# Clearing the sums of the modulation in five pieces, behind the split of h

## The chip, the cores and the metric

The kernel runs on one core of one Trainium2 chip. The metric is the device time of one execution in microseconds (us), taken as the median of several runs. All data is 32-bit floating point.

## What is computed

The reference passes 256 positions of 1024 channels through three layers. Each layer has two halves, a mixer (attention in the first two layers, a convolution module in the third) and a feed-forward part, so there are six stages, s = 0 to 5. Each half has this form:

```python
mod = c_act @ ada_w[i] + ada_b[i]          # 6 x 1024 numbers for each layer
sh, sc, g = ...                            # three of the six for each half
h = rms_norm(x, g_pre) * (1.0 + sc) + sh
x = x + g * rms_norm(mixer_or_ffn(h), g_post)
```

The modulation `mod` is a product of one vector with a 1024 x 6144 matrix in each layer. It does not depend on x, so a layer's modulation can be worked out while an earlier stage runs.

## The kernel before

Every weight matrix comes from memory in units of 128 x 1024 (512 KB) into `raw`, issued by SyncE in an order written out by hand. ScalarE rounds a unit to its high part `whi` (L835), VectorE forms the low part `wlo = raw - whi` (L1129), and TensorE multiplies three times (high by high, high by low, low by high: `col_product`, L474, and `row_product`, L487). The input h of a stage is split in the same way into `h_hi` and `h_lo`.

A feed-forward stage (`gated`) has 22 steps (i, j). A step has two column products of 24 matmuls each and one row product of 12 (`down`). VectorE makes `act32` (L1433) and its low part `a_lo` (L1440) for each `down`.

**The modulation.** `acc` (128 x 6144) holds partial sums of one layer's modulation. `acc_init` on GpSimd clears a range of its columns and then loads the bias into row 0. VectorE adds one 128 x 512 product after another (`gemv_step`, L1141), spread over the steps of a stage; before the first of a cleared range it waits for the bias (`gemv_start`). TensorE sums over the partitions at the stage's end. In stages 1 and 3, columns 0 to 5120 are cleared for the next layer by one memset (L388), once TensorE has read what the old layer left there; the first two iterations of the stage still add into columns 5120 to 6144, which belong to the old layer. In stages 2 and 4 the last 1024 columns are cleared. `gemv_start(s + 2)` stands on VectorE in front of iteration 1 of stages 1 and 3, and the first product into the cleared columns comes in iteration 2.

**The entry of a stage.** When a stage has ended, for each half t of the 256 positions: VectorE writes the new x (L1238), ScalarE squares it (L846), GpSimd raises the mean to the power -1/2 (L428), VectorE scales x into `xs` (L1177), and TensorE transposes `xs` into `work` (L536, 8 transposes for each half). Then VectorE and ScalarE apply scale and shift to the transposed blocks (L1184, L899), ScalarE rounds them to `h_hi` (L904), and VectorE subtracts for `h_lo` (L1189, four instructions, each of which raises `hlo` by one). The first `col_product` of the stage starts at the first `h_lo`.

GpSimd runs through its list in order. In stages 1 and 3 the list is: the two powers L428, then `acc_init`, then the powers of the stage's end (`rstd_y`).

Of the kernel before, what the change touches and what calls it, by code (L numbers as in the profile page):

```python
# [26 lines left out]
D = 1024  # L27
# [32 lines left out]
def build(nc, x, c, rel_bias, ada_w, ada_b, norm_g, moba_w_qkv, moba_w_o, diff_w_qkv, diff_w_o,  # L60
# [4 lines left out]
    with ExitStack() as ctx:  # L65
        def sb(name, shape, dt=F32):
            return ctx.enter_context(nc.sbuf_tensor(name, shape, dt))

        def sem(name):
            return ctx.enter_context(nc.semaphore(name))  # L70
# [8 lines left out]
        acc = sb("acc", [P, 6 * D])  # L79
# [60 lines left out]
        for bank, g0, g1 in ((1, 1, 4), (2, 4, 6)):  # L140
            for g in range(g0, g1):
                at = sum(PAR_ROWS[g0:g])
# [25 lines left out]
        acc_zero, acc_bias = sem("acc_zero"), [sem(f"acc_bias{n}") for n in range(1, 7)]  # L168
# [10 lines left out]
        hT, h32v, h32a, hhi, hlo = sem("hT"), sem("h32v"), sem("h32a"), sem("h_hi_done"), sem("h_lo_done")  # L179
# [26 lines left out]
        def need(eng, s, v):  # L206

            if not (isinstance(v, int) and v <= 0):
                eng.wait_ge(s, v)
# [170 lines left out]
        @block.gpsimd  # L380
        def _(pool):
            def row(src):

                return bass.AP(src.tensor, src.offset, [[0, P], [1, D]])

            def acc_init(n, layer, lo_c, hi_c):

                pool.memset(acc[:, lo_c:hi_c], 0.0).then_inc(acc_zero, 1)  # L388
                pool.wait_ge(acc_zero, n)
                bias = ada_b[layer:layer + 1, lo_c:hi_c] if layer < 2 else mod_b_2[0:1, lo_c:hi_c]  # L390
                pool.dma_start(acc[0:1, lo_c:hi_c], bias).then_inc(acc_bias[n - 1], 16)

            def gains(layer):
                need(pool, x_ready, 4 * layer)
                post = ((norm_g[layer, 1], norm_g[layer, 3]) if layer < 2
                        else (norm_post_mix_2[0], norm_post_ffn_2[0]))
                for g, src in zip((Ga, Gf), post):
                    pool.dma_start(g[:], row(src)).then_inc(gain_loaded, 16)
                if layer == 2:
                    pool.dma_start(b2row, a_pw2_b_2[0:1, :]).then_inc(b2_loaded, 16)  # L400

            def rstd_y(s, t):

                n, c = 2 * s + t, slice(t, t + 1)
                pool.wait_ge(ssy_done, 2 * n + 1)
                pool.tensor_scalar(msy[:, c], ssy[:, 2 * t:2 * t + 1], EPS, None, ALU.add).then_inc(msy_done, 1)  # L406
                pool.wait_ge(ssy_done, 2 * n + 2)
                pool.wait_ge(msy_done, n + 1)
                pool.tensor_tensor(msy2[:, c], msy[:, c], ssy[:, 2 * t + 1:2 * t + 2], ALU.add).then_inc(msy2_done, 1)
                pool.wait_ge(msy2_done, n + 1)  # L410
                pool.tensor_tensor(rsy[:, c], msy2[:, c], mhalf, ALU.pow).then_inc(rsy_done, 1)

            acc_init(1, 0, 0, 2 * D)
            pool.memset(ident[:], 0.0).then_inc(id_zero, 1)
            pool.wait_ge(id_zero, 1)
            pool.affine_select(out=ident[:], in_=ident[:], compare_op=ALU.not_equal, fill=1.0, base=0,
                               pattern=[[-1, P]], channel_multiplier=1).then_inc(consts, 1)
            pool.memset(ones[:], 1.0).then_inc(consts, 1)
            pool.memset(mhalf, -0.5).then_inc(consts, 1)
            pool.memset(eps2, 2 * EPS).then_inc(consts, 1)  # L420
            pool.memset(xt_eps[:, :, D:D + 1], (D * EPS) ** 0.5).then_inc(consts, 1)
            pool.memset(lneps, LN_EPS).then_inc(consts, 1)
            acc_init(2, 0, 2 * D, 6 * D)
            pool.wait_ge(consts, 6)
            for s in range(LAST + 1):
                for t in range(TT):
                    pool.wait_ge(ssx_done, 2 * s + t + 1)
                    pool.tensor_tensor(rsx[:, t:t + 1], ssx[:, t:t + 1], mhalf, ALU.pow).then_inc(rsx_done, 1)  # L428
                if s in (2, 4):
                    pool.wait_ge(mod_gf, s // 2)  # L430
                    acc_init(s + 2, s // 2, 5 * D, 6 * D)
                    gains(s // 2)
                elif s in (1, 3):
                    pool.wait_ge(mod_ga, s // 2 + 1)
                    pool.wait_ge(mod_cols, s + 1)
                    acc_init(s + 2, s // 2 + 1, 0, 5 * D)
                if s == 0:
                    pool.wait_ge(rel_row, 1)
                    pool.dma_start(rel_small, relrow).then_inc(rel_stored, 16)
                    pool.wait_ge(rel_stored, 16)  # L440
                    pool.wait_ge(ld[3], 16)
                    for lo_c, hi_c in ((0, 2 * P), (2 * P, 3 * P)):
                        src = bass.AP(rel_small.tensor, rel_small.offset + 1, [[1, P], [REL, H], [1, hi_c - lo_c]])
                        pool.dma_start(head_bias[:, :, lo_c:hi_c], src).then_inc(bias_loaded, 16)
                    gains(0)
                if s == 2:
                    def head_rstd(i):
                        for at in range(2 * TT):
                            t = at % TT
                            pool.wait_ge(oss, i * 4 + at + 1)  # L450
                            pool.tensor_tensor(mso[:, t:t + 1], sso[:, t:t + 1], eps2, ALU.add).then_inc(oms, 1)
                            pool.wait_ge(oms, i * 4 + at + 1)
                            pool.tensor_tensor(rso[:, t:t + 1], mso[:, t:t + 1], mhalf, ALU.pow)\
                                .then_inc(ors, 1)
                    with pool.Fori(0, NI_A) as i:
                        head_rstd(i)
                if s == 4:
                    pool.wait_ge(lms_done, 1)
                    pool.tensor_tensor(ln_rs, ln_ms, mhalf.broadcast_to([P, TT]), ALU.pow).then_inc(lrs_done, 1)
                for t in range(TT):  # L460
                    rstd_y(s, t)
# [663 lines left out]
        def _(dve):  # L1125
# [29 lines left out]
            def gemv_start(n):  # L1155
                dve.wait_ge(acc_bias[n - 1], 16)
# [213 lines left out]
            def gated(s):  # L1370
# [70 lines left out]
                                      ALU.subtract).then_inc(alo, 1)  # L1441

                def both(i, more):
                    if isinstance(i, int) and i == 1 and s < 5:
                        gemv_start(s + 2)
                    step(i, 0, more)
                    step(i, 1, more)

                gemv_start(s + 1)
                sweep(dve, 4 if s == 5 else 2, NI_F, s, both)  # L1450
                gate_f(s)

# [168 lines left out]
```

## Time and profile before

| | |
|---|---|
| median of 3 runs | 1054.37 us |
| lowest and highest run | 1051.28, 1055.65 us |
| span of the profiled execution | 1056.5 us |
| TensorE matmul busy | 981.8 us, 93% |
| VectorE busy | 853.2 us, 81% |
| ScalarE busy | 543.3 us, 51% |
| GpSimd busy | 68.9 us, 7% |
| mean granted TensorE clock | 0.953 of full |

The profiled execution is one execution of its own; the profile gives its span, from the first to the last instruction, and no separate time. The span is 2.1 us above the median of the runs. PE is TensorE, PEld its weight loads, DVE VectorE, ACT ScalarE, POOL GpSimd, SP SyncE. Stage 1 enters at about 153 us, stage 2 at 359, stage 3 at 497, stage 4 at 701 and stage 5 at 846.

### The profile page before, as it was taken

The page shows a single profiled execution, that of the slowest core. Times are in us where ns is not written, and L with a number is a line of the kernel's source. Part 1 is how long each engine was busy: PE and PEld are TensorE (multiplying, and loading weights), DVE is VectorE, ACT ScalarE, POOL GpSimd, SP SyncE. Part 2 cuts the span into 40 slices and gives each one's busy share as a digit, 9 for nine tenths or more (in the row PEclk, how much of TensorE's full clock was granted, in tenths as well). Part 3 has the DMA queues.
Part 4 walks back from the last instruction along what each step waited for, and adds up shares of the span by engine and source line. Part 5 has one row for each costly group of instructions (what it writes and reads, how often), then busy time and mean ns, then how long its engine had stood idle before and what let it go on. Part 6 is the DMA issues. An engine that isn't in the chain of part 4 may idle for free.

```text
span 1056.5 us, 19816 instructions
## 1 busy us (share of the span) xinstructions
PE 981.8 (93%) x6740; PEld 902.7 (85%) x6740; DVE 853.2 (81%) x1354; ACT 543.3 (51%) x1013; POOL 68.9 (7%) x114
## 2 busy tenths in 40 slices
PE   3899997999999998998799999989998989999997
PEld 2899976999999787996699999979996789999995
DVE  6779987888878786776888878879998789987875
ACT  2464444444444464664444444449997455555542
POOL 3100012000000201112200000020000010000001
PEclk9999996999999898998799999989998979999999
DMA  9999971999999766561299999993230448666540
GB/s 339 325 329 321 327 228 49 338 315 313 306 307 319 221 198 177 158 203 40 62 338 315 307 309 315 311 281 108 81 120 0 129 132 280 215 185 190 181 120 40
DMA packets 259077, 233.39 MB, mean 221 GB/s; under 512 B 7513, under 2 KB 208986, under 8 KB 259034
## 3 DMA queue, kind: packets, MB, share of 16 engines
q1 hardware_dynamic: 256256, 226.52, 70.4%
q0 software_dynamic: 1536, 4.81, 1.4%
q10 hardware_dynamic: 1242, 1.51, 0.4%
q8 instruction: 24, 0.39, 0.2%
q14 instruction: 19, 0.16, 0.0%
HBM read 231.75 MB, written 1.06 MB: 220 GB/s over the span
## 4 chain that ended last, share of the span: by engine, by line
PE 78%; DVE 11%; issue 4%; ACT 3%; DMA 2%; POOL 1%; DVEq 0%; POOLq 0%; ACTq 0%
PE work L474 45%; PE Y L487 23%; PE work L647 4%; DVE mix L1506 2%; DVE wlo L1129 2%; PE work L536 1%; DVE xs L1177 1%; DMA ada_raw<-in_ada_w 1%; PE Y L750 1%; DVE acc L1141 1%; POOL small L428 1%; DVE mix L1232 1%; PE Y L547 1%; ACT whi L835 1%; ACT xs L923 1%
## 5 line engine op out<-in xcount | busy, mean ns | idle before, releaser
L1129 DVE TENSOR_TENSOR wlo<-raw,whi 128x1024 fp32r<-128x1024 f32 x286 | 347.0, 1221 | 95.2 <-ACT whi L835 94.2
L474 PE MATMUL work<-h_hi,whi 128*128 128x256 f32 x1440 | 410.0, 285 | 11.7 <-DVE h_lo L1189 11.7
L474 PE MATMUL work<-h_lo,whi 128*128 128x256 f32 x1440 | 407.0, 283 | 0.0
L474 PE MATMUL work<-h_hi,wlo 128*128 128x256 f32 x1440 | 407.0, 283 | 0.0
L835 ACT ACTIVATE whi<-raw 128x1024 fp32r<-128x1024 f32 x286 | 298.4, 1055 | 135.9 <-PE work L474 66.9
L474 PEld LDWEIGHTS work<-h_hi,whi 128*128 128x128 f32 x1440 | 276.0, 192 | 17.0 <-issue 13.7
L474 PEld LDWEIGHTS work<-h_lo,whi 128*128 128x128 f32 x1440 | 275.6, 191 | 3.1
L474 PEld LDWEIGHTS work<-h_hi,wlo 128*128 128x128 f32 x1440 | 276.1, 192 | 0.0
L1141 DVE SCALAR_TENSOR_TENSOR acc<-ada_raw,csil,acc 128x512 f32 (+1 forms) x256 | 191.0, 746 | 4.0 <-DMA ada_raw<-in_ada_w 1.7
L487 PE MATMUL Y<-whi,ab_hi 128*128 128x512 f32 x328 | 107.8, 410 | 1.9 <-DVE ab_lo L1249 1.9
L487 PE MATMUL Y<-wlo,ab_hi 128*128 128x512 f32 x328 | 105.2, 402 | 0.0
L487 PE MATMUL Y<-whi,ab_lo 128*128 128x512 f32 x328 | 104.7, 400 | 0.0
L487 PEld LDWEIGHTS Y<-wlo,ab_hi 128*128 128x128 f32 x328 | 63.1, 192 | 15.4
L487 PEld LDWEIGHTS Y<-whi,ab_lo 128*128 128x128 f32 x328 | 62.9, 192 | 15.3
L487 PEld LDWEIGHTS Y<-whi,ab_hi 128*128 128x128 f32 x328 | 57.4, 193 | 11.4 <-DVE ab_lo L1249 2.3
L1028 ACT ACTIVATE mix<-work 128x256 f32<-128x256 f32 x44 | 16.9, 384 | 76.0 <-PE work L474 76.0
L1506 DVE SCALAR_TENSOR_TENSOR mix<-mix,taps 128x256 f32<-128x256 f32 x128 | 51.3, 477 | 0.0
L406 POOL TENSOR_SCALAR small<-ssy 128x1 f32<-128x1 f32 x12 | 2.7, 222 | 726.3 <-ACT xs L923 725.9
L1073 ACT ACTIVATE whi<-ident,taps 128x128 fp32r<-128x128 f32 x104 | 40.3, 388 | 0.0
L1073 ACT ACTIVATE wlo<-ident,taps 128x128 fp32r<-128x128 f32 x104 | 40.3, 388 | 0.0
L536 PE MATMUL work<-ident,xs 128*128 128x128 f32 x96 | 22.7, 422 | 18.8 <-DVE xs L1177 18.8
L536 PEld LDWEIGHTS work<-ident,xs 128*128 128x128 f32 x96 | 19.2, 226 | 20.7 <-issue 12.1
(187 smaller groups left out, 1162.8 us busy)
## 6 DMA issues: line engine op xcount, KB each, us to landing
ada_raw<-in_ada_w SPq DMA_DIRECT2D x88, 512.0 KB, 6.8
raw<-in_ffn_w_in SPq DMA_DIRECT2D x88, 512.0 KB, 7.2
ada_raw<-in_mod_w SPq DMA_DIRECT2D x48, 512.0 KB, 6.4
raw<-in_ffn_w_out SPq DMA_DIRECT2D x44, 512.0 KB, 5.2
raw<-in_f_up_w SPq DMA_DIRECT2D x44, 512.0 KB, 4.1
raw<-in_moba_w_qkv SPq DMA_DIRECT2D x24, 512.0 KB, 7.3
raw<-in_diff_w_qkv SPq DMA_DIRECT2D x24, 512.0 KB, 4.9
raw<-in_a_pw_w SPq DMA_DIRECT2D x24, 512.0 KB, 5.1
```

What stands on the lines that cost most here:

```text
L428: pool.tensor_tensor(rsx[:, t:t + 1], ssx[:, t:t + 1], mhalf, ALU.pow).then_inc(rsx_done, 1)
L474: mm = pe.matmul(dst, w[:, u, ws], h[:, k, :], start=(k == 0 and m == 0), stop=(k == KT - 1 and m == 2))
L487: mm = pe.matmul(Y[:, 2 * t + f, :], a[:, ts], w[:, u, f * 512:(f + 1) * 512], start=(first and m == 0), stop=(end and m == 2))
L536: mm = pe.transpose(work[:, k // 2, at:at + P], xs[:, t, k * P:(k + 1) * P], ident[:])
L547: mm = pe.matmul(mod_bank[0][:, KT + m:KT + m + 1], first_raw(b, 0)[:, q, n * P:(n + 1) * P], csil[:, q:q + 1], start=(q == 0), stop=(q == 1))
L647: mm = pe.matmul(work[:, 1, t * S:(t + 1) * S], h[:, k, ts], w[:, 4:6, ws], start=(k == 0 and m == 0), stop=(k == KT - 1 and m == 2))
L835: act.activation(whi[:, u, :], raw[:, u, :], ACT.Copy).then_inc(hi[u], 1)
L1028: act.activation(gate[:, j, :], work[:, 2 * j, 0:S], ACT.Silu).then_inc(gate_done, 1)
L1073: d = act.activation(diag[w][:, m, :], ident[:], ACT.Copy, scale=taps[:, j, 36 + w * NP + m:37 + w * NP + m])
L1129: dve.tensor_tensor(wlo[:, u, :], raw[:, u, :], whi[:, u, :].bitcast(F32), ALU.subtract).then_inc(lo[u], 1)
L1141: dve.scalar_tensor_tensor(at, ada_raw[:, k, q % 2, :], csil[:, ccol:ccol + 1], at, ALU.mult, ALU.add).then_inc(gemv, 1)
L1506: v = dve.scalar_tensor_tensor(sums, u[:, m:m + S], w, sums, ALU.mult, ALU.add)
```

## The change

One memset becomes one for each 1024 columns, in every call of `acc_init`, and the count that GpSimd waits for follows. In stages 1 and 3 GpSimd waits for the fourth `h_lo` of the stage before it clears. On VectorE the wait for the bias, `gemv_start(s + 2)`, moves from the front of iteration 1 to its end.

```diff
             def acc_init(n, layer, lo_c, hi_c):
 
-                pool.memset(acc[:, lo_c:hi_c], 0.0).then_inc(acc_zero, 1)
-                pool.wait_ge(acc_zero, n)
+                for at in range(lo_c, hi_c, D):
+                    pool.memset(acc[:, at:at + D], 0.0).then_inc(acc_zero, 1)
+                pool.wait_ge(acc_zero, 6 * ((n - 1) // 2) + hi_c // D)
                 bias = ada_b[layer:layer + 1, lo_c:hi_c] if layer < 2 else mod_b_2[0:1, lo_c:hi_c]
                 pool.dma_start(acc[0:1, lo_c:hi_c], bias).then_inc(acc_bias[n - 1], 16)
...
                 elif s in (1, 3):
                     pool.wait_ge(mod_ga, s // 2 + 1)
                     pool.wait_ge(mod_cols, s + 1)
+                    pool.wait_ge(hlo, 4 * s + 4)
                     acc_init(s + 2, s // 2 + 1, 0, 5 * D)
...
                 def both(i, more):
+                    step(i, 0, more)
+                    step(i, 1, more)
                     if isinstance(i, int) and i == 1 and s < 5:
                         gemv_start(s + 2)
-                    step(i, 0, more)
-                    step(i, 1, more)
```

## Rows read from the trace of the kernel before

**Rows 1.** The page's chain that ended last: shares of the span by engine.

```profile
PE 78%; DVE 11%; issue 4%; ACT 3%; DMA 2%; POOL 1%; DVEq 0%; POOLq 0%; ACTq 0%
```

**Rows 2.** Chain in order of time, entries of stages 1 and 5: start, length, what.

```profile
161.44 4.84 DVE xs L1177
...
852.95 2.81 PE work L536 x12
```

**Rows 3.** Timeline at the entries of stages 1, 2, 3, 5: start, duration, instruction.

```profile
160.03 0.75 DVE L1177 TENSOR_SCALAR xs<-xt,small 128x1024 f32<-128x1024 f32 x1 [0.29 <-POOL small L428]
...
161.35 4.37 POOL L388 MEMSET acc<- 128x5120 f32 x1
161.44 4.83 DVE L1177 TENSOR_SCALAR xs<-xt,small 128x1024 f32<-128x1024 f32 x1 [0.65 <-POOL small L428]
...
366.44 1.41 DVE L1177 TENSOR_SCALAR xs<-xt,small 128x1024 f32<-128x1024 f32 x1 [0.65 <-POOL small L428]
...
503.17 0.75 DVE L1177 TENSOR_SCALAR xs<-xt,small 128x1024 f32<-128x1024 f32 x1 [0.29 <-POOL small L428]
...
852.05 0.75 DVE L1177 TENSOR_SCALAR xs<-xt,small 128x1024 f32<-128x1024 f32 x1 [0.29 <-POOL small L428]
...
853.46 0.76 DVE L1177 TENSOR_SCALAR xs<-xt,small 128x1024 f32<-128x1024 f32 x1 [0.65 <-POOL small L428]
```

**Rows 4.** GpSimd's memsets by shape: count, busy us, mean ns of one.

```profile
L388 POOL MEMSET acc<- 128x5120 f32 x2 | 8.7, 4366 | 0.0
...
L388 POOL MEMSET acc<- 128x1024 f32 x2 | 1.9, 951 | 0.0
```

**Rows 5.** Windows, L474 alone: length, matmuls, weight loads, clock, DMA share, GB/s.

```profile
169.92:183.65 13.73, 13.73 (x96) 13.52 (x96) 0.82 0.22 57
513.05:525.97 12.92, 12.92 (x96) 12.71 (x96) 0.88 0.26 60
858.22:872.48 14.26, 14.26 (x96) 14.05 (x96) 0.79 0.30 94
```

**Rows 6.** Chain in order of time, first steps of stage 1.

```profile
183.65 2.80 PE Y L487 x12
186.45 5.65 PE work L474 x48
```

**Rows 7.** All waits of TensorE from 167 to 360 us: total, times, longest.

```profile
PE work L474 <- DVE h_lo L1189: 1.6, 1, 1.6
```

**Rows 8.** Timeline of VectorE, first steps of stages 1 and 3.

```profile
172.17 1.53 DVE L1141 SCALAR_TENSOR_TENSOR acc<-ada_raw,csil,acc 128x512 f32<-128x512 f32 x2
176.57 1.23 DVE L1129 TENSOR_TENSOR wlo<-raw,whi 128x1024 fp32r<-128x1024 f32 x1 [2.88 <-ACT whi L835]
...
181.00 0.41 DVE L1440 TENSOR_TENSOR ab_lo<-mix,ab_hi 128x256 fp32r<-128x256 f32 x1
...
203.54 0.42 DVE L1440 TENSOR_TENSOR ab_lo<-mix,ab_hi 128x256 fp32r<-128x256 f32 x1
...
518.89 1.22 DVE L1129 TENSOR_TENSOR wlo<-raw,whi 128x1024 fp32r<-128x1024 f32 x1 [2.06 <-ACT whi L835]
```

**Rows 9.** Timeline of VectorE and GpSimd at the end of stage 0.

```profile
154.33 0.19 POOL L409 TENSOR_TENSOR small<-small,ssy 128x1 f32<-128x1 f32 x1 [0.55 <-ACT xs L923]
...
156.25 1.27 DVE L1238 SCALAR_TENSOR_TENSOR xt<-mix,small,xt 128x1024 f32<-128x1024 f32 x1
156.42 1.15 POOL L409 TENSOR_TENSOR small<-small,ssy 128x1 f32<-128x1 f32 x1 [0.50 <-ACT xs L923]
```

**Rows 10.** GpSimd's issue of the bias in stage 1, from the timeline.

```profile
166.02 0.64 POOL L391 DMA_DIRECT2D acc<-in_ada_b  x1 [0.30 <-POOL acc L388]
```

**Rows 11.** DMA issues: the slowest bias load: count, KB, us to landing.

```profile
acc<-in_ada_b POOLq DMA_DIRECT2D x1, 16.0 KB, 5.7
```

**Rows 12.** Chain in order of time, start of the kernel.

```profile
0.73 1.81 POOL acc L388
```

**Rows 13.** Timeline of GpSimd, start of the kernel.

```profile
4.59 3.50 POOL L388 MEMSET acc<- 128x4096 f32 x1
...
12.70 0.74 POOL L428 TENSOR_TENSOR small<-small 128x1 f32<-128x1 f32 x1 [3.79 <-ACT xs L846]
```

## The prediction

> **What bounds the kernel now.** I read the page's chain first, then the chain in order of time at the entries of the stages, then the timeline there. The chain that ended last lies on TensorE for 78% and on VectorE for 11% of the span [rows 1]. Between the entries TensorE sets the pace: from 167 to 360 us it waited for another engine once, for the first h_lo, 1.6 us [rows 7], and the chain there is nothing but its matmuls, 48 for column products in 5.65 us, then 12 for a row product in 2.80 [rows 6]. So what VectorE, GpSimd or the loads lose inside a feed-forward stage costs nothing while they stay ahead of TensorE, and what delays the entry of a stage costs its full length.
>
> At the entry of stage 1 the chain passes through the second scaling of x, L1177, for 4.84 us [rows 2]. The timeline shows what is odd about it: the first scaling, the same shape, took 0.75 us, the second 4.83, and 0.09 us before the second began GpSimd had started the memset of 5120 columns, 4.37 us [rows 3]. The same instruction in three other settings tells the cause. In stage 5, which clears nothing, the second scaling took 0.76; in stage 2, where the memset has 1024 columns and takes 0.951 [rows 4], it took 1.41 [rows 3]. The excess over 0.75 is 0.01, 0.66 and 4.08 for memsets of 0, 0.95 and 4.37: the last two differ by 3.42, and so do the memsets. The scaling is held for the memset's length. Stage 3 repeats stage 1, so there are two such places.
>
> **What is removed.** GpSimd now waits for the fourth h_lo of the stage, which comes after the second scaling, so the scaling falls to 0.75: 4.08 less in each place. Not all of this arrives. In stage 5 the chain runs from the first scaling through 12 transposes in one piece, 2.81 us [rows 2], and the second scaling is ready in time; there TensorE is late next. So I take stage 5 as the pattern. From the start of the first scaling to the first matmul of the stage it took 858.22 - 852.05 = 6.17, in stage 1 169.92 - 160.03 = 9.89, in stage 3 513.05 - 503.17 = 9.88 [rows 3, 5]. The gain at the first matmul is 3.72 + 3.71 = 7.43. The entries of stages 2 and 4 clear 1024 columns as before, in one memset and at the old place; nothing changes there.
>
> **What is kept of it.** TensorE does not start at full speed. The first 96 column matmuls of stages 1, 3 and 5 took 13.73, 12.92 and 14.26, at mean granted clocks of 0.82, 0.88 and 0.79 [rows 5]; at the pace of the later steps they take 2 x 5.65 = 11.30 [rows 6]. The excess, 2.43, 1.62 and 2.96, is time at the lower level, 1.2 GHz, after the waits of the entry. The change alters what TensorE did before the restart, and I can't tell which excess it will meet, so I take the mean, 2.34, for both: 2 x 2.34 - (2.43 + 1.62) = 0.63 lost. The ends are 2 x 1.62, a gain of 0.81, and 2 x 2.96, a loss of 1.87.
>
> **What is added.** Five memsets of 0.951 are 4.76 us in place of 4.37 [rows 4]. They start behind the fourth h_lo, where before the pair of gemv steps began: 172.17 - 3.72 = 168.45 in stage 1 [rows 8], and end at about 173.2. What is queued behind them on GpSimd is the bias (0.30 to its issue, 0.64 for the issue [rows 10], at most 5.7 to land [rows 11]), so it is there by 179.9; after it comes only the rstd of the stage's end. VectorE asks for the bias at the moved gemv_start, behind the a_lo of step (1,1), which ended at 203.96 [rows 8], now about 200.2. The cover is 20 us, and the wait costs nothing. The products that gemv_start now stands behind go to the old layer's columns, so nothing else moves, and SyncE's queue is not touched: its loads wait for VectorE's and ScalarE's progress, which comes earlier with TensorE.
>
> The memsets now run beside VectorE's gemv steps and low parts, and the trace of before has no memset beside these. From below the cost is nothing. From above, VectorE stands until all five have ended: the pair of gemv steps ends at 173.2 + 1.53 = 174.7 in place of 170.0, 4.76 late. VectorE then had 2.88 idle in stage 1 and 2.06 in stage 3 before the next low part, which waits for ScalarE [rows 8], and a_lo of the first step was ready 183.65 - 181.41 = 2.23 before its row product [rows 6, 8]. Taking 2.23 for both, 5.11 and 4.29 cover 4.76 but for 0.5 in stage 3. I take nothing: a memset reads no operand. The nearest row has a GpSimd instruction that does read two: it took 0.19 with VectorE free of such work, and 1.15, until 157.57, beside VectorE's L1238, which ended at 157.52 [rows 9].
>
> The Trainium skill has a rule that speaks against the new place. In GPSIMD Engine Reference, section Key points, GpSimd contends with VectorE instructions in a 2-port mode or with two SBUF inputs, and gemv steps and low parts have two; by it the sum would be 0.5 worse. SBUF — State Buffer, section Who interferes with whom, limits the second kind to GpSimd instructions that read SBUF; by it the sum stays. No run here shows a memset beside such an instruction.
>
> At the start of the kernel the first memset, of 2048 columns, is on the chain with 1.81 us [rows 12]. As two of 0.951 it is 1.90: 0.1 lost. The second, 3.50, becomes 3.80, hidden: GpSimd idles 3.79 after its bias issue [rows 13]; uncovered it would cost 0.3.
>
> **The sum.** 7.43 - 0.63 - 0.1 = 6.7 us. The profiled execution spans 1056.5, so one like it would span 1049.8; its span is 2.1 above the median of the runs, and the median becomes 1054.37 - 6.7 = 1047.7. Half a per cent, 5.3 us, is about what a measurement of this kernel can tell.
>
> **The rivals.**
>
> The clock takes it back. If both entries meet 2.96, 7.43 - 1.87 - 0.1 = 5.46 is left. The entries of stages 2 and 4 also come at another moment; if each lost the spread seen, 2.96 - 1.62 = 1.34, 2.8 would be left, so 1048.9 to 1051.6, with 1050.3 in the middle. For it speaks that the excess differs between entries of like form; against it that it would have to fall badly nearly everywhere.
>
> The gain does not reach the end. If the loads set the pace of a feed-forward stage, TensorE would only wait later; 1050.7 if one place gives its gain, 1054.4 if none. The same holds if the scaling were held by something else. Against it stand the single wait of 1.6 [rows 7] and the three memset lengths with their delays.
>
> VectorE is locked out at the new place. The cost is 0.5: 1048.2, still faster.
>
> Slower: the bias comes too late. If memsets and VectorE held each other up, the memsets could stretch; past the cover of 20 us each further us stands on VectorE at gemv_start, and past its 2.23 of lead on TensorE, in two places. For 0.5% slower it takes (6.7 + 5.3) / 2 = 6 us beyond these in each place, a bias some 28 us late: 1059.7. The memsets would need 33 us for 4.76 of work. Only their new neighbours speak for it.
>
> **How the numbers follow.** Forecast 0.67, clock 0.16, gain that does not reach the end 0.08, lock-out 0.07, late bias 0.02. Forecast and lock-out are faster by over 0.5%, 0.74; clock and lost gain are within it, 0.24; slower 0.02. The low end takes both excesses at 1.62, 7.43 + 0.81 - 0.1 = 8.1, and one spread of 1.34 won at the other entries, 9.5, or 1044.9; the runs of before themselves lie up to 3.1 below their median, so 1044.0. The high end is that of the clock's case, 1051.6. The forecast's own range is 1044.9 to 1049.1.
>
> **What would show it.** In stages 1 and 3 the second L1177 at 0.75 to 0.8, off the chain; 6.2 us from the first scaling to the first matmul; five memsets of about 0.95 from the fourth h_lo on; the next gemv pair still near 1.53 (3 or more would be the lock-out); no wait on the bias at iteration 2; the first 96 matmuls at 12.9 to 14.3. A second scaling still near 4.8, a wait of TensorE for VectorE in the first steps, or an excess above 3 would make it wrong.

## The result, and the profile after

The changed kernel took 1043.33 us (median of 4 runs, 1041.79 to 1046.88) beside 1054.26 for the kernel before (4 runs, 1051.28 to 1055.65). The ratio is 0.9902, with an interval of 0.9883 to 0.9920: 10.3 us faster by the ratio where 6.7 were forecast, and the median lies 0.7 below the low end of the range. Two later measurements of the same kernel gave 0.9910 (0.9890 to 0.9931) and 0.9916 (0.9894 to 0.9939), 9.5 and 8.9 us. Their medians, 1044.95 and 1046.00, lie inside the range, so it is partly the draw of four runs that the first one fell outside. The direction and the places were right; the forecast gain was a quarter to a third too small in all three.

The profiled execution took 1044.48 and spans 1042.7, so 1.8 us lie around a span. Against the first profile of before that is 13.8 less, more than the runs gained: that execution, with its 1056.5 of span, was one of the longer ones of its kernel.

The timeline of the changed kernel at the entry of stage 1, first VectorE, then GpSimd (start, duration, instruction), answers to [rows 3, 8, 10]:

```profile
158.33 0.75 DVE L1179 TENSOR_SCALAR xs<-xt,small 128x1024 f32<-128x1024 f32 x1 [0.29 <-POOL small L429]
159.74 0.76 DVE L1179 TENSOR_SCALAR xs<-xt,small 128x1024 f32<-128x1024 f32 x1 [0.65 <-POOL small L429]
...
166.75 1.53 DVE L1143 SCALAR_TENSOR_TENSOR acc<-ada_raw,csil,acc 128x512 f32<-128x512 f32 x2
169.38 1.23 DVE L1131 TENSOR_TENSOR wlo<-raw,whi 128x1024 fp32r<-128x1024 f32 x1 [1.09 <-ACT whi L837]
...
166.99 4.54 POOL L389 MEMSET acc<- 128x1024 f32 x5 [7.29 <-DVE h_lo L1191]
171.82 0.64 POOL L392 DMA_DIRECT2D acc<-in_ada_b  x1 [0.30 <-POOL acc L389]
```

The second scaling takes 0.76 in place of 4.83. The five memsets run from 166.99 to 171.53, and beside them the gemv pair takes 1.53 and the low part 1.23, to the digit what they took before without a memset [rows 8].

The chain of the changed kernel, in order of time, entry and first matmuls of stages 1 and 3:

```profile
159.23 2.81 PE work L538 x12
...
166.29 10.16 PE work L476 x84
...
498.42 14.30 PE work L476 x96
```

The chain now passes through 12 transposes in one piece, as it did in stage 5 before [rows 2]. What is new is the piece of 84 matmuls in 10.16: that is 0.121 each, close to the pace of the later steps, 5.65 for 48. The windows of TensorE's column matmuls show it with the granted clock (length, matmuls, weight loads, clock, DMA share, GB/s), beside [rows 5]:

```profile
164.30:176.46 12.16, 11.81 (x96) 11.44 (x96) 1.00 0.28 70
498.42:512.72 14.30, 14.30 (x96) 14.09 (x96) 0.79 0.23 58
845.31:858.64 13.33, 13.33 (x96) 13.13 (x96) 0.85 0.30 93
```

In stage 1, whose first matmul started at 164.50, the clock is at its upper level from that matmul on, which it was in no entry of [rows 5]. The first 96 matmuls take 176.46 - 164.50 = 11.96 there, where the prediction expected 12.9 to 14.3. In stage 3 the clock is not up: 14.30.

### The profile page after: what moved, and what is told of

The parts are those of the page before. It is cut to its first block, busy times and chain, and to the rows that moved or that the text cites. A ratio compares the mean times of both kernels' runs of the same rounds, so it can differ in the third digit from the quotient of the medians.

```text
span 1042.7 us, 19826 instructions
## 1 busy us (share of the span) xinstructions
PE 971.0 (93%) x6740; PEld 894.1 (86%) x6740; DVE 844.6 (81%) x1354; ACT 542.9 (52%) x1013; POOL 69.6 (7%) x126
## 4 chain that ended last, share of the span: by engine, by line
PE 68%; DVE 16%; issue 6%; ACT 3%; DMA 3%; SPq 2%; POOL 1%; DVEq 0%; POOLq 0%; ACTq 0%
PE work L476 39%; PE Y L489 21%; DVE wlo L1131 4%; DVE acc L1143 3%; DMA ada_raw<-in_ada_w 3%; DVE mix L1508 3%; SPq L248 2%; PE work L538 2%; PE work L649 2%; PE work L512 1%; DVE mix L1234 1%; ACT whi L837 1%; PE Y L752 1%; ACT work L901 1%; ACT xs L925 1%
## 5 line engine op out<-in xcount | busy, mean ns | idle before, releaser
L476 PE MATMUL work<-h_hi,whi 128*128 128x256 f32 x1440 | 408.7, 284 | 12.7 <-DVE h_lo L1191 12.4
L476 PE MATMUL work<-h_lo,whi 128*128 128x256 f32 x1440 | 405.8, 282 | 0.0
L476 PE MATMUL work<-h_hi,wlo 128*128 128x256 f32 x1440 | 405.7, 282 | 0.0
L476 PEld LDWEIGHTS work<-h_hi,whi 128*128 128x128 f32 x1440 | 274.6, 191 | 18.3 <-issue 14.6
L476 PEld LDWEIGHTS work<-h_lo,whi 128*128 128x128 f32 x1440 | 274.1, 190 | 3.1
L476 PEld LDWEIGHTS work<-h_hi,wlo 128*128 128x128 f32 x1440 | 274.9, 191 | 0.0
L489 PE MATMUL Y<-wlo,ab_hi 128*128 128x512 f32 x328 | 103.1, 395 | 0.0
L980 ACT ACTIVATE mix<-mix,small 128x128 f32<-128x128 f32 (+1 forms) x48 | 21.4, 447 | 32.2 <-DVE small L1281 32.2
L1037 ACT ACTIVATE ab_hi<-mix 128x256 fp32r<-128x256 f32 x66 | 26.9, 407 | 18.7 <-DVE mix L1424 18.3
```

The source lines that it names most:

```text
L476: mm = pe.matmul(dst, w[:, u, ws], h[:, k, :], start=(k == 0 and m == 0), stop=(k == KT - 1 and m == 2))
L489: mm = pe.matmul(Y[:, 2 * t + f, :], a[:, ts], w[:, u, f * 512:(f + 1) * 512], start=(first and m == 0), stop=(end and m == 2))
L980: act.activation(pr[:, g, a:b], pr[:, g, a:b], ACT.Exp, bias=mneg[:, m:m + 1], accum_out=msum[:, m:m + 1]).then_inc(ex_done, 1)
L1037: act.activation(a_hi[:, j, :], act32[:, j, :], ACT.Copy).then_inc(ahi, 1)
```

## The experiments

Two theories. **A**, the one on record: the change is worth the two held scalings, and what TensorE loses to the clock behind an entry is a draw of the execution. **C**, formed on the profiles of the first four runs: the held scaling cut the entry's transposes in two, and this hole kept the clock low into the stage; with the hole goes a part of the excess (the time that the first 96 matmuls take above 11.30). (B, its forerunner, had the stall cost clock in later stages too.)

**The kernel before, again.**

> The kernel before, unchanged, to see how its executions spread and which waits its stages meet. Theory A (the change is worth the two held scalings, 7.4 us, and what lies above it in the pair of profiles is the TensorE clock of single executions): a ratio within 0.998 to 1.002, and a profile in which the second scaling of stages 1 and 3 again takes 4.8 us while the ends of stages 0 and 2 differ from the first profile by 1 to 4 us. Theory B (the stall also costs clock for good, in the stages after it): the same time, and the ends of stages 0 and 2 as in the first profile, within 0.5 us.

1054.03 (12 runs, 1050.71 to 1056.33), ratio 0.9996 (0.9981 to 1.0011), span 1052.1. The second scaling is 4.83 again in both stages. From the first scaling of stage 2 to that of stage 3 it took 133.90 in place of 138.13: 4.2 us of difference in a stretch that no edit touches. The end of stage 0 differed by 0.3 only, less than A's 1 to 4. So single executions of one kernel differ by some us, as A says, and stage 2's share of the first pair's 13.8 was such a draw.

**The changed kernel, again.**

> The changed kernel, unchanged. Theory A: over more executions the gain comes down to 6 to 9 us, a ratio of 0.9915 to 0.9945. Theory B: it stays at 9 to 12 us, a ratio of 0.988 to 0.9915.

1044.95 (6 runs, 1042.68 to 1046.68), ratio 0.9910 (0.9890 to 0.9931), 9.5 us. This is on B's side of the border between the two, but its interval reaches A's. In the profile the first 96 matmuls took 11.96 in stage 1 and 503.18 + 10.16 - 501.52 = 11.82 in stage 3. The chain in stage 3, whose first matmul started at 501.52:

```profile
503.18 10.16 PE work L476 x84
```

**The wait without the five pieces.** The clearing stays one memset:

```diff
-                for at in range(lo_c, hi_c, D):
-                    pool.memset(acc[:, at:at + D], 0.0).then_inc(acc_zero, 1)
-                pool.wait_ge(acc_zero, 6 * ((n - 1) // 2) + hi_c // D)
+                pool.memset(acc[:, lo_c:hi_c], 0.0).then_inc(acc_zero, 1)
+                pool.wait_ge(acc_zero, n)
```

> Only the wait for the fourth h_lo and the moved wait for the bias; the clearing stays one memset of 5120 columns. If the place of the memset does it all, the second scaling takes 0.75, the memset 4.37 behind it, and the time is that of the whole change within 2 us. If the five pieces are needed to let VectorE in at the new place, the first gemv pair of stages 1 and 3 takes 3 us or more in place of 1.53, and the gain falls by up to 1 us.

1045.22, ratio 0.9912 (0.9893 to 0.9931): the whole gain, with the second scaling at 0.76, and the gemv pair beside the one memset at 1.53. The five pieces are not needed. The wait for h_lo and the moved wait for the bias were not run apart.

**The five pieces without the wait.** The other half of the same diff, on the kernel before.

> Only the five memsets, at the old place, beside the second scaling; the wait for the bias stays where it was. If GpSimd gives VectorE its turn between two memsets, the second scaling takes 1.4 us as in stage 2, the entry 6.5 in place of 9.9, and nearly the whole gain is there, 6 to 7 us. If VectorE has to wait for all five, the scaling takes about 5.0 and the time is that of before or up to 1 us more.

1054.66, ratio 1.0002 (0.9986 to 1.0018). The timeline, VectorE and then GpSimd:

```profile
161.80 4.98 DVE L1178 TENSOR_SCALAR xs<-xt,small 128x1024 f32<-128x1024 f32 x1 [0.65 <-POOL small L429]
...
161.72 4.52 POOL L389 MEMSET acc<- 128x1024 f32 x5
```

VectorE gets no turn between two memsets: the scaling ends 0.54 after the last of five, as it ended 0.55 after the one before [rows 3]. So the gain comes from the place.

These profiles led to C: in the three with the scaling held, the stretch from stage 1's first scaling to stage 2's took 204.84 to 205.30, in the three with it free 199.51 to 199.53. That is 5.3 to 5.8 less, where the first matmul came only 3.72 earlier. The hole of C is the 3.45 us of idle time that the timeline of TensorE in stage 1 of the kernel before shows between the two halves of the transposes:

```profile
160.94 1.94 PE L536 MATMUL work<-ident,xs 128*128 128x128 f32 x8 [2.12 <-DVE xs L1177]
166.33 1.97 PE L536 MATMUL work<-ident,xs 128*128 128x128 f32 x8 [3.45 <-DVE xs L1177]
```

**The hole filled, the scaling still held.** On the kernel before, TensorE gets 15 transposes of a constant between the two halves of the entry, in stages 1 and 3:

```diff
+            def idle_fill(bank, count):
+                for _ in range(count):
+                    pe.transpose(bank, ident[:], ident[:])
...
                         if t == TT - 1 and k % 2:
                             mm.then_inc(hT, 1)
+                    if t == 0 and s in (1, 3):
+                        idle_fill(Y[:, 3, 0:P], 15)
```

> The kernel before, with 15 more transposes of a constant between the two halves of the entry's transposes in stages 1 and 3, into a PSUM bank that nobody reads; the scaling stays held for 4.8 us. Theory C (the hole of 3.5 us between the two halves is what keeps the TensorE clock low into the stage): from the first scaling to the first matmul it stays 9.9 us, but the first 96 column matmuls of stages 1 and 3 fall from 13.3 on average to about 11.9, and the time falls by 2 to 4 us. Theory A (the excess is a draw of the execution): the first 96 matmuls stay at 12.9 to 14.3 on average, and the time stays within 1 us of before, or grows by what the fillers delay.

1052.03 (12 runs), ratio 0.9968 (0.9954 to 0.9983): 3.4 us faster for work that computes nothing. The timeline of TensorE in stage 1:

```profile
161.47 1.94 PE L540 MATMUL work<-ident,xs 128*128 128x128 f32 x8 [2.15 <-DVE xs L1183]
163.20 2.73 PE L528 MATMUL Y<-ident 128*128 128x128 f32 x15
166.85 1.09 PE L540 MATMUL work<-ident,xs 128*128 128x128 f32 x8 [0.93 <-DVE xs L1183]
170.05 0.36 PE L474 MATMUL work<-h_hi,whi 128*128 128x256 f32 x1 [2.10 <-DVE h_lo L1195]
```

Windows of the same stretch (length, then busy share and count of PE, PEld, DVE, ACT and POOL, granted clock, DMA share, GB/s), first of this kernel, then of the kernel before:

```profile
164.00:165.00 1.00, 1.00 (x7) 1.00 (x6) 1.00 (x1) 0.00 (x0) 1.00 (x1) 0.50 0.00 0
165.00:166.00 1.00, 0.93 (x8) 0.69 (x6) 1.00 (x1) 0.00 (x0) 1.00 (x1) 0.95 0.00 0
...
169.00:170.00 1.00, 0.00 (x0) 0.00 (x0) 1.00 (x3) 1.00 (x4) 0.00 (x0) 1.00 0.00 0
```

```profile
165.00:166.00 1.00, 0.00 (x0) 0.00 (x0) 1.00 (x1) 0.00 (x0) 0.72 (x1) 0.50 0.00 0
...
169.00:170.00 1.00, 0.08 (x1) 0.11 (x1) 0.95 (x3) 1.00 (x4) 0.00 (x0) 0.50 0.00 0
```

In stage 1, without the hole, the clock comes up while the scaling is still held, stays up through the idle time that follows, and stage 1 starts at 2.4 GHz: its first 96 matmuls take 181.94 - 170.05 = 11.89 by the chain, which reads `171.78 10.16 PE work L474 x84` here as in the changed kernel. The second eight transposes take 1.09 in place of 1.97 too, so the first matmul comes 9.49 after the first scaling, 0.4 earlier. A had no such term.

Stage 3 missed C's number: its first 96 matmuls took 12.89, no less than the 12.92 of [rows 5]. The clock came up there too before the second transposes, which took 1.10, but then it fell again, in a pause of 2.10 us as long as that of stage 1. It was up again by 510. The windows:

```profile
505.00:506.00 1.00, 0.00 (x0) 0.00 (x0) 1.00 (x3) 1.00 (x3) 0.00 (x0) 1.00 0.01 1
...
507.00:508.00 1.00, 1.00 (x5) 1.00 (x6) 0.47 (x2) 1.00 (x3) 0.00 (x0) 0.50 0.00 0
```

Of the 3.4 us in the runs, the earlier first matmuls of the two stages are 0.8; for the rest, 2.6 us (1.0 to 4.1 by the interval), A has no term.

**A shorter hole.** Three of the five memsets go back to the old place:

```diff
+                    pool.memset(acc[:, 0:3 * D], 0.0).then_inc(acc_zero, 3)
                     pool.wait_ge(hlo, 4 * s + 4)
-                    acc_init(s + 2, s // 2 + 1, 0, 5 * D)
+                    acc_init(s + 2, s // 2 + 1, 0, 5 * D, 3 * D)
```

where the new last argument is the number of columns that are cleared already.

> The changed kernel, but three of the five memsets stand at the old place, beside the second scaling, and two behind the fourth h_lo. The scaling takes about 3.4 us and the entries of stages 1 and 3 about 8.2 us in place of 6.2, 4.0 us lost in all by theory A. By theory C there is a hole of some 1.7 us between the transposes again, and some clock goes too: 4 to 8 us lost against the changed kernel, with the first 96 matmuls above 12.5.

1050.27, ratio 0.9957 (0.9944 to 0.9970), 4.3 to 5.8 us worse by the ratios than the three measurements of the changed kernel. The scaling took 3.12 where 3.4 were expected, the entries 8.2 and 8.4, and the first 96 matmuls 14.4 in stage 1 and 13.8 in stage 3: the lower part of C's range. The direct 4.0 is most of it, so this run alone does not tell A from C.

**The rest of the clearing behind h_lo too.** In stages 2 and 4:

```diff
                 if s in (2, 4):
                     pool.wait_ge(mod_gf, s // 2)
+                    pool.wait_ge(hlo, 4 * s + 4)
                     acc_init(s + 2, s // 2, 5 * D, 6 * D)
```

> The changed kernel, with the clearing of the last 1024 columns in stages 2 and 4 (and the loads of gains behind it) put behind the fourth h_lo as well. The second scaling there falls from 1.41 to 0.76, and the entries from 6.46 to 6.17 us: 0.6 us gained in all by theory A, which no measurement here can tell from nothing. By theory C up to 2 us more, if the gap of 0.4 us between the transposes of these stages costs clock as well.

1044.80, ratio 0.9901 (0.9881 to 0.9921). The scaling fell to 0.76 and both entries to 6.17, as expected; 0.3 us each is too little to be told from the changed kernel, and the 2 us more that C allowed did not show. Stage 3 met a low clock in this profile, as in the first of the changed kernel.

**The gaps of the entry filled.** On the changed kernel, 8 transposes of a constant before the entry's own and 7 behind them, in stages 1 to 5:

```diff
                 if s:
+                    idle_fill(work[:, 3 if s == 1 else 1, 0:P], 8)
                     pe.wait_ge(mod_cols_used, s + 1)
...
                             mm.then_inc(hT, 1)
+                if s:
+                    idle_fill(Y[:, 3, 0:P], 7)
```

> The changed kernel, with transposes of a constant in the two gaps of TensorE at the entries of stages 1 to 5: 8 before the transposes and 7 behind them, into banks that nobody reads. Theory C: the clock stays at its upper level through every entry, the first 96 matmuls take 11.7 in stages 1, 3 and 5, stages 2 and 4 gain too, and the time falls by 2 to 5 us below the changed kernel. Theory A has the same sign for the fillers but no reason why the changed kernel should need fewer of them than the one before. If the fillers delay the first matmul instead, up to 1 us an entry is lost, 5 us slower.

1043.48, ratio 0.9884 (0.9866 to 0.9902). By the ratios this is 1.9 to 3.4 us below the three measurements of the changed kernel, but the intervals overlap, so a gain is not shown. The entries kept their length. The stretches behind the entries of stages 1 and 3 took 199.52 and 199.60, as in the changed kernel where its clock is up. The rest of C's list was missed: the first 96 matmuls of stage 5 took 12.32, as in the second and third profile of the changed kernel, and from stage 2 to 3 it took 136.22, from stage 4 to 5 144.78, no gain on the changed kernel's 134.17 to 135.45 and 144.66 to 145.03.

**The changed kernel a third time, beside both additions.**

> The changed kernel once more, beside the next one. Theory C: ratio 0.989 to 0.9925, and the first 96 column matmuls of stage 1 at 11.8 us as in the three profiles so far with the scaling free; theory A would let stage 1 meet 13 to 14 us as before about as often.

1046.00 (6 runs, 1043.10 to 1048.45), ratio 0.9916 (0.9894 to 0.9939). Stage 1 took 199.52 once more.

> The changed kernel with both additions: fillers in the gaps of TensorE at the entries, and the last 1024 columns cleared behind the fourth h_lo in stages 2 and 4 too. Theory C: the excess at the entries of stages 1, 3 and 5 stays below 1 us in every profile, and the two together are worth 2 to 4 us against the changed kernel, a ratio of 0.986 to 0.989 against the kernel before. If the fillers were luck, it comes out with the changed kernel within 1 us.

1042.98 (5 runs, 1041.70 to 1043.46), ratio 0.9881 (0.9859 to 0.9903): 3.0 us below the changed kernel by the medians on the same chip. It is the fastest version here, though the two intervals overlap. All five runs lie below the changed kernel's median; the longer half of its executions is what seems to be gone, but that is not shown. The first 96 matmuls of stage 5 took 12.33, an excess of 1.03 where C had less than 1.

## Why the prediction was wrong

**What failed is the clock's term of the sum,** "what is kept of it". The prediction read the excess of the first 96 matmuls from three entries, 1.6 to 3.0 us, and put their mean after the change, with 1.62 as the lower end. Two of the three were the held entries themselves. The change closes the hole in their transposes, and in stage 1 this lowers the excess, so the rows could not bound it from below. What the profiles of a free scaling without fillers show in its place: 11.96 - 11.30 = 0.66 in stage 1, in all five; in stage 3, 0.52 in three of them and 3.00 in two. The stretches between the first scalings of successive stages show it, worked out from the timelines of the profiles:

| kernel | stage 1 to 2 | stage 3 to 4 |
|---|---|---|
| before, before again, five pieces alone | 205.01, 205.30, 204.84 | 204.20, 204.72, 204.34 |
| changed (three profiles) | 199.52, 199.51, 199.52 | 202.09, 199.59, 199.61 |
| wait alone, rest behind too | 199.53, 199.52 | 199.60, 202.09 |
| hole filled, scaling held | 202.77 | 203.77 |
| three of five memsets held | 203.89 | 203.59 |
| entry filled, without and with the rest behind | 199.52, 199.52 | 199.60, 199.60 |

The means of the held and the free ones without fillers (the first row, and the second and third together) are 205.05 and 199.52, 204.42 and 200.60: 5.53 + 3.82 = 9.35 us, which lies within what the three measurements gave, 8.9 to 10.3. (The spans of the same profiles differ by 12.7 on the average; most of the rest lies in stage 2 and behind the entry of stage 5, which no edit touches, so the agreement is no proof of the size.) The first matmul came 3.72 earlier in stage 1 and 9.88 - 6.39 = 3.49 in stage 3, 7.2 in all. The clock's term is the remainder, 9.35 - 7.2 = +2.1, where the prediction had -0.63. Nearly all of it is in the first 96 matmuls: in stage 1 they took 13.73, 14.02 and 13.42 held and 11.96 free, 1.8 less, and in stage 3 12.92, 13.45 and 12.92 held and 11.82 or 14.30 free, 0.3 less on the average. The 1.8 of stage 1 is clear of the spread of its profiles; the 0.3 of stage 3 is not.

**What held.** The second scaling fell to 0.76, the entry of stage 1 to 6.17 with TensorE's transposes late next, as read from stage 5; stage 3's came 0.2 later than that. The whole gain reached the end: inside the stages TensorE kept its pace. From 164 to 355 us it waited for another engine once, `PE work L476 <- DVE h_lo L1191: 1.6, 1, 1.6`, as before [rows 7]. The wait for the bias cost nothing, and the first memset of the kernel, now two, took 1.85 on the chain in place of 1.81.

**The rivals.** VectorE was not locked out at the new place, as the rows of the gemv pair and the low part show. Of the two wordings in the Trainium skill, that of SBUF — State Buffer, section Who interferes with whom, agrees with the trace: an instruction with two SBUF inputs was not slowed by a GpSimd instruction that only writes. The late bias did not come: it was issued at 171.82, and the wait for it stands behind the `a_lo` of step (1,1), which ended at 196.76. The clock rival named the term that failed, but with the wrong sign on the average. In stage 3 of the first profile of the changed kernel it did take some back: 14.30 for the 96 matmuls, more than the 12.92 of [rows 5].

**What stays open.** Stage 1 met the upper level in all five profiles of a free scaling without fillers, stage 3 in three of five. What decides it between executions was not tried. Nor is the hole's share in stage 3 shown by filling: there the filled kernel took 203.77, inside the gap between the two groups but near the held one. And the absence of a hole is not enough: stage 5 has its transposes in one piece in every kernel, yet its first 96 matmuls took 12.32 to 14.29 in the ten profiles without fillers there, and its 14.26 was the largest of [rows 5]. So the hole as the cause of the low clock is shown for stage 1 alone.

## What to carry to other kernels

A large clear on GpSimd belongs where VectorE has no such scaling on the path, and cutting it in pieces does not make it harmless: its place does. When a stall sits between two bursts of TensorE, look for the clock behind it as a part of its price, and don't take the excess of stalled entries as what is left after the stall is gone. Where the effect is 1%, take several profiles of each kernel, since one pair differed by 13.8 us where the runs differed by 10.

## What was not expected of the hardware

Five memsets back to back held VectorE's scaling as one does, 4.98 against 4.83. SBUF — State Buffer in the Trainium skill, in the section named above, has GpSimd and a VectorE instruction in a 2-port mode share a pair of ports, which the first to issue holds for its whole instruction; here VectorE did not get it at any of the four borders between the memsets either. And TensorE's clock, once up, lasted through idle time in one entry and not in the other: in the filled kernel it stayed up in stage 1 from about 165 to the first matmul at 170.05, through pauses of 0.93 and 2.10 us, and in stage 3 it fell in a pause of 2.10 us, with one of 0.38 before it.
